# Gated DeltaNet layer of a two-layer decoder trunk: y transposed by DMA, norm weight folded into the output weights, k and v scaled by GpSimd

**Trace summary.** One profiled execution on the slowest core, in us unless ns is written; L12 is line 12 of the kernel. 1 busy time (PEld: TensorE's weight loads), 2 busy tenths in 40 slices (PEclk: granted clock), 3 DMA queues, 4 the chain that ended last, 5 costly groups with the idle time before them and its releaser, 6 DMA issues.

```text
span 1665.7 us, 42618 instructions; the slowest of 8 cores (1657.4 to 1665.7 us)
## 1 busy us (share of the span) xinstructions
PE 1479.2 (89%) x13180; PEld 835.2 (50%) x13372; DVE 1055.9 (63%) x1657; ACT 1033.5 (62%) x2418; POOL 844.6 (51%) x1425
## 2 busy tenths in 40 slices
PE   2579999889989899999988689989999999999997
PEld 2345655555556555565655434444444444444443
DVE  2668888889888888888887526654444444444221
ACT  4869999999999999999999724431111111111211
POOL 5447766667656767667666522334333333332233
PEclk9889999999999999999999989999999999999998
DMA  8533100200000102100003264444432121220242
GB/s 195 100 52 53 27 3 2 28 2 3 2 2 2 28 2 34 21 3 3 2 5 62 40 157 132 130 127 78 75 53 48 31 46 31 47 34 18 101 153 101
DMA packets 33528, 84.70 MB, mean 51 GB/s; under 512 B 3872, under 2 KB 4128, under 8 KB 33312
## 3 DMA queue, kind: packets, MB, share of 16 engines
q0 software_dynamic: 20496, 37.82, 14.6%
q1 hardware_dynamic: 12816, 44.15, 8.3%
HBM read 103.00 MB, written 16.78 MB: 72 GB/s over the span
## 4 chain that ended last, share of the span: by engine, by line
PE 57%; ACT 15%; issue 12%; DVE 7%; POOL 6%; DMA 2%; POOLq 1%; ACTq 0%; DVEq 0%; SPq 0%
PE psum L219 55%; DVE conv L1013 3%; ACT L657 3%; PE psum L220 2%; ACT sc_t L657 2%; POOL xs L1662 2%; ACT X L657 2%; ACT sq L657 1%; DMA wn<-pre_norm_w 1%; ACT conv L657 1%; ACT oj L657 1%; DVE U L1013 1%; ACT vt L657 1%; POOL rk L1412 1%; DVE scrB L1013 1%
## 5 line engine op out<-in xcount | busy, mean ns | idle before, releaser
L1013 DVE SCALAR_TENSOR_TENSOR conv<-psum,gcw,conv 128x512 f32<-128x512 f32 x384 | 285.6, 747 | 18.8 <-ACT conv L657 2.1
L219 PE MATMUL psum<-yT,scwa 128*128 128x512 bf16 x1003 | 223.6, 382 | 2.7 <-ACT yT L980 1.6
L219 PE MATMUL psum<-yT,gw 128*128 128x512 bf16 x1004 | 221.3, 379 | 1.1
L657 ACT ACTIVATE scrB<-psum 128x512 f32<-128x512 f32 x64 | 38.3, 598 | 289.5 <-PE psum L219 289.5
L219 PE MATMUL psum<-hT,yT 128*128 128x512 bf16 x717 | 181.7, 387 | 7.7 <-POOLq L170 2.6
L1013 DVE SCALAR_TENSOR_TENSOR U<-psum,E_l,U 128x512 bf16<-128x512 f32 x192 | 143.5, 747 | 34.6 <-PE psum L219 33.3
L1014 DVE TENSOR_TENSOR sc_cu<-psum,scrA 128x512 f32<-128x512 f32 x64 | 44.3, 692 | 190.7 <-PE psum L219 187.9
L1014 DVE TENSOR_TENSOR Mb<-psum,mask 128x512 bf16<-128x512 f32 x192 | 132.2, 689 | 49.2 <-PE psum L219 45.6
L219 PEld LDWEIGHTS psum<-yT,scwa 128*128 128x128 bf16 x1024 | 100.8, 99 | 123.7 <-issue 5.0
L219 PEld LDWEIGHTS psum<-yT,gw 128*128 128x128 bf16 x1024 | 100.1, 98 | 120.9
L1013 DVE SCALAR_TENSOR_TENSOR sc_t<-sc_cu,sc_cw,sc_t 128x512 f32<-128x512 f32 x128 | 96.2, 752 | 72.9 <-POOL sc_t L1680 66.2
(11 more groups left out here) (170 smaller groups left out, 3438.9 us busy)
## 6 DMA issues: line engine op xcount, KB each, us to landing
xs<-x SPq DMA_DIRECT2D x16, 512.0 KB, 4.4
scwa<-w_sc POOLq DMA_DIRECT2D x32, 256.0 KB, 5.6
mid<-xs SPq DMA_DIRECT2D x16, 512.0 KB, 5.2
xs<-mid SPq DMA_DIRECT2D x16, 512.0 KB, 3.5
gw<-w_sc POOLq DMA_DIRECT2D x32, 256.0 KB, 5.5
out<-xs SPq DMA_DIRECT2D x16, 512.0 KB, 2.6
AQ<-x SPq DMA_DIRECT2D x8, 512.0 KB, 6.4
yT<-x SPq DMA_DIRECT2D x8, 512.0 KB, 6.6
```

What stands on the lines that cost most here:

```text
L219: mm = lambda out, l, r, start=True, stop=True: e.matmul(out, lhsT=l, rhs=r, start=start, stop=stop)
L657: act = lambda out, i, f, **kw: e.activation(out=out, in_=i, func=f, **kw)
L1013: stt = lambda o, a, s, b, op0, op1: e.scalar_tensor_tensor(out=o, in0=a, scalar=s, in1=b, op0=op0, op1=op1)
```

**Old kernel.**

| | us |
|---|---|
| Time, median of 3 runs (lowest to highest) | 1679.27 (1675.47 to 1683.54) |
| The profiled execution's own time | 1667.53 |
| Its span on the slowest core | 1665.7 |
| TensorE busy, share of the span | 1479.2 (89%) |
| VectorE busy | 1055.9 (63%) |
| ScalarE busy | 1033.5 (62%) |
| GpSimd busy | 844.6 (51%) |
| Chain that ended last: PE / ACT / issue / DVE / POOL | 57% / 15% / 12% / 7% / 6% |

**Computes.**

```python
q, k, v = silu(causal_conv4(h @ w_in))            # q, k L2-normed; T = 2048 tokens, 16 value heads of 128
kb, vb  = k * beta, v * beta
u, w    = solve(I + tril(kb k^T * decay, -1), (vb, kb * exp(g)))
v_new   = u - w S;   o = (q * exp(g)) S + (tril(q k^T) * decay) v_new
S       = S * state_decay + (k * exp(g_last - g))^T v_new
y       = rms_norm(o, norm_w) * silu(z)            # over the 128 columns of a head
out     = y @ w_out                                # contraction over 16 heads x 128
```

**Change tried.**

1. The output of a chunk, `yb`, is in two buffers instead of one. TensorE's four transposes of it (`ytr`) and ScalarE's copy out of PSUM with the norm weight as scale (`ycopy`) are gone; the sync engine issues one DMA transpose of 128x512 bf16 per chunk, SBUF to SBUF, each after the one before it has landed. ScalarE's squares of `o` are written to `yb` instead of a tile of their own.
2. The norm weight is multiplied into the 16 tiles of the output weights by VectorE (`fold`, 128x1024 bf16 each), in the last windows.
3. k and v leave PSUM as one ScalarE copy of 768 columns (`kv_copy`) instead of one copy of 256 columns for k and four scaled copies of 128 columns for v. GpSimd scales v in one operation (`vscale`) and k in one instead of four (`kscale`).
4. `qd` is in two buffers.
5. The program order of the pipeline's operations is new on TensorE, ScalarE, VectorE and GpSimd.

```diff
-        qd = gb_("qd", [128, 8, 128], BF16)
+        qd = [gb_(f"qd{i}", [128, 8, 128], BF16) for i in range(2)]
-        ktv = gb_("ktv", [128, 2, 128], BF16)
+        kvt = gb_("kvt", [128, 6, 128], BF16)
-        yb = gb_("yb", [128, 4, 128], BF16)
-        oj = gb_("oj", [128, 4, 128], BF16)
+        yb = [gb_(f"yb{i}", [128, 4, 128], BF16) for i in range(2)]
...
             def vv(n, c):
-                freed(e, ("tr", n, c))
+                e.wait_ge(S("bv"), x + 1)
...
-            def ytr(n, c):
-                b = take(e, ("yt", n, c))
-                e.wait_ge(S("yb"), 2 * n + c + 1)
-                pr = pbank(b).bitcast(BF16)
-                for h in range(4):
-                    m = tr(pr[:, h * 128:(h + 1) * 128], yb[:, h, :])
-                m.then_inc(S("yt_mm"), 1)
...
             def out_proj(l, t):
+                if l == 0:
+                    e.wait_ge(S("yt"), 16 * (49 + t))
...
-                            e.wait_ge(S(f"wo{j // 4}"), 16 * (l + 1))
+                            if l == 0:
+                                e.wait_ge(S("folded"), j // 4 + 1)
+                            else:
+                                e.wait_ge(S(f"wo{j // 4}"), 32)
...
-            def ktv_copy(n, c):
+            def kv_copy(n, c):
                 x = 2 * n + c
                 e.wait_ge(S("tr_mm"), x + 1)
                 e.wait_ge(S("kd"), x)
-                act(ktv[:].rearrange("p a b -> p (a b)"), gbank(("tr", n, c)).bitcast(BF16)[:, 0:256],
-                    AF.Copy).then_inc(S("ktv"), 1)
-
-            def vscale(n, c):
...
-                for h in range(4):
-                    col = 4 * grp(n) + h
-                    i = act(bv[:, 4 * c + h, :], pr[:, (2 + h) * 128:(3 + h) * 128], AF.Copy,
-                            scale=beta[:, chk(n, c), col:col + 1])
-                i.then_inc(gfree(("tr", n, c)), 1)
+                e.wait_ge(S("bv"), x)
+                act(kvt[:].rearrange("p a b -> p (a b)"), gbank(("tr", n, c)).bitcast(BF16)[:, 0:768],
+                    AF.Copy).then_inc(gfree(("tr", n, c)), 1)
...
             def osquare(n, c):
+                if x >= 2:
+                    e.wait_ge(S("yt"), 16 * (x - 1))
...
-            def ycopy(n, c):
...
-                act(yT[:, 4 * grp(n):4 * grp(n) + 4, t0:t0 + 128],
-                    gbank(("yt", n, c)).bitcast(BF16)[:, 0:512].rearrange("p (a b) -> p a b", b=128),
-                    AF.Copy, scale=gnw[:, 0:1]).then_inc(gfree(("yt", n, c)), 1)
...
             def yy(n, c):
-                e.wait_ge(S("yt_mm"), x)
+                if x >= 2:
+                    e.wait_ge(S("yt"), 16 * (x - 1))
...
+            def fold(k):
+                e.wait_ge(S(f"wo{k}"), 16)
+                e.wait_ge(S("gnw2"), 1)
+                for j in range(4 * k, 4 * k + 4):
+                    i = e.tensor_scalar(out=wout0(j), in0=wout0(j), scalar1=gnw[:, 0:1], scalar2=None, op0=ALU.mult)
+                i.then_inc(S("folded"), 1)
...
             def kscale(n, c):
-                for h in range(4):
-                    i = e.tensor_scalar(out=kd[:, 4 * c + h, :], in0=ktv[:, h // 2, :],
-                                        scalar1=kdr[wof(n) % 2][:, cc_(n, c), h:h + 1], scalar2=0.0,
-                                        op0=ALU.mult, op1=ALU.add)
-                i.then_inc(S("kd"), 1)
+                e.tensor_tensor(out=kd[:, 4 * c:4 * c + 4, :].rearrange("p (k h) t -> p k h t", h=2),
+                                in0=kvt[:, 0:2, :].unsqueeze(2).to_broadcast([128, 2, 2, 128]),
+                                in1=kdr[wof(n) % 2][:, cc_(n, c), :].rearrange("p (k h) -> p k h", h=2).unsqueeze(
+                                    3).to_broadcast([128, 2, 2, 128]), op=ALU.mult).then_inc(S("kd"), 1)
+
+            def vscale(n, c):
+                freed(e, ("tr", n, c))
+                if n >= 1:
+                    e.wait_ge(S("v_mm"), 2 * (n - 1) + c + 1)
+                col = 4 * grp(n)
+                e.tensor_tensor(out=bv[:, 4 * c:4 * c + 4, :], in0=kvt[:, 2:6, :],
+                                in1=beta[:, chk(n, c), col:col + 4].unsqueeze(2).to_broadcast([128, 4, 128]),
+                                op=ALU.mult).then_inc(S("bv"), 1)
...
 (sync engine)
+            e.wait_ge(S("gates"), 1)
+            e.wait_ge(S("E_l"), 1)
+            for n in range(NSTEP):
+                for c in range(2):
+                    x, t0 = 2 * n + c, tok(n, c)
+                    e.wait_ge(S("yb"), x + 1)
+                    if x:
+                        e.wait_ge(S("yt"), 16 * x)
+                    e.dma_start_transpose(out=yT[:, 4 * grp(n):4 * grp(n) + 4, t0:t0 + 128],
+                                          in_=yb[x % 2][:].rearrange("p a b -> p (a b)")).then_inc(S("yt"), 16)
             phase_end(e, 1)
```

More of the change, by code:

```diff
@@ L432, in pe_program @@
                 w0, w1, w2, w3 = s, s - 1, s - 2, s - 3
+                if 0 <= w2 < NW:
+                    kk(2 * w2 + 1, 1)
+                if 1 <= w1 < NW:
+                    c_half(8 * w1 + 4, 0)
+                    c_half(8 * w1 + 4, 1)
+                if 0 <= w3 < NW:
+                    s_prod(2 * w3 + 1, 1)
+                if 0 <= w2 < NW:
+                    m_lv(2 * w2, 5)
+                    z_half(2 * w2, 0, 0)
+                    z_half(2 * w2, 0, 1)
+                    ktr(2 * w2, 1)
+                    q_lv(2 * w2, 5)
+                    x_lv(2 * w2, 5)
+                    z_half(2 * w2, 1, 0)
+                    z_half(2 * w2, 1, 1)
+                    m_lv(2 * w2, 6)
+                    x0(2 * w2 + 1)
+                    ks(2 * w2, 0)
                 if 1 <= w1 < NW:
@@ L435, in pe_program @@
                 if 0 <= w2 < NW:
-                    m_lv(2 * w2 + 1, 1)
[L437 to L448, removed]
+                    q_lv(2 * w2, 6)
+                if 1 <= w1 < NW:
+                    css_one(w1, 0)
+                    css_one(w1, 1)
+                    c_half(8 * w1 + 5, 1)
+                if 0 <= w2 < NW:
+                    vv(2 * w2, 0)
+                    m_lv(2 * w2 + 1, 1)
+                    gg(2 * w2, 1)
                 if 1 <= w1 < NW:
@@ L452, in pe_program @@
                     s_prod(2 * w2, 0)
+                    q_lv(2 * w2 + 1, 1)
+                    x_lv(2 * w2 + 1, 1)
+                if 1 <= w1 < NW:
+                    css_one(w1, 2)
+                    css_one(w1, 3)
+                    c_half(8 * w1 + 6, 1)
+                if 0 <= w2 < NW:
+                    m_lv(2 * w2 + 1, 2)
+                    o_prod(2 * w2, 0)
                     q_lv(2 * w2 + 1, 2)
                     x_lv(2 * w2 + 1, 2)
-                    o_prod(2 * w2, 0)
+                    gg(2 * w2 + 1, 0)
+                    ks(2 * w2, 1)
                 if 1 <= w1 < NW:
-                    c_half(8 * w1 + 6, 1)
+                    c_half(8 * w1 + 7, 0)
                 if 0 <= w2 < NW:
                     m_lv(2 * w2 + 1, 3)
-                    ks(2 * w2, 1)
-                if 0 <= w3 < NW:
-                    ytr(2 * w3 + 1, 1)
                 if 1 <= w1 < NW:
-                    c_half(8 * w1 + 7, 0)
                     c_half(8 * w1 + 7, 1)
@@ L474, in pe_program @@
                     m_lv(2 * w2 + 1, 4)
+                    ktr(2 * w2 + 1, 0)
                 if 0 <= w1 < NW:
                     ee(2 * w1, 0, 0)
+                if 0 <= w2 < NW:
+                    q_lv(2 * w2 + 1, 4)
+                    x_lv(2 * w2 + 1, 4)
+                if 0 <= w1 < NW:
                     ee(2 * w1, 0, 1)
[L478 to L481, removed]
                     kk(2 * w1, 0)
                 if 0 <= w2 < NW:
-                    ytr(2 * w2, 0)
+                    s_prod(2 * w2, 1)
                     o_prod(2 * w2, 1)
-                    s_prod(2 * w2, 1)
-                    m_lv(2 * w2 + 1, 5)
                 if 0 <= w1 < NW:
@@ L490, in pe_program @@
                     ee(2 * w1, 1, 1)
+                if 0 <= w2 < NW:
+                    m_lv(2 * w2 + 1, 5)
+                if 0 <= w1 < NW:
                     kk(2 * w1, 1)
                 if 0 <= w2 < NW:
+                    z_half(2 * w2 + 1, 0, 0)
+                    q_lv(2 * w2 + 1, 5)
+                    x_lv(2 * w2 + 1, 5)
                     gg(2 * w2 + 1, 1)
[L494 to L497, removed]
+                    z_half(2 * w2 + 1, 0, 1)
+                    ks(2 * w2 + 1, 0)
                 if 1 <= w0 < NW:
@@ L528, in pe_program @@
                     m_lv(2 * w1, 2)
+                    ee(2 * w1 + 1, 1, 1)
                 if 0 <= w2 < NW:
@@ L541, in pe_program @@
                     c_half(8 * w0 + 2, 1)
+                if 0 <= w2 < NW:
+                    vv(2 * w2 + 1, 1)
                 if 0 <= w1 < NW:
@@ L833, in act_program @@
             act(fl(kd0), f2(gl), AF.Exp).then_inc(S("gc"), 1)
-            for s in range(NW + 3):
-                w0, w1, w2, w3 = s, s - 1, s - 2, s - 3
+            for s in range(NW + 4):
```

(283 more changed lines are left out.)

290 lines of the change are left out of this document (16 added, 274 removed).

**Predicted.** The prediction took ScalarE to bound layer 0's 64 chunks before, and TensorE and VectorE after; 0.9 us less per chunk gives about 58 us, so 1679 - 58 + 4 = 1625 us, range 1580 to 1675.

**Outcome.** Faster: a run takes 2.6% less time than it did.

The changed kernel took 1633.99 us (1632.61 to 1664.66, 4 runs) against 1677.37 us for the kernel before: a ratio of 0.9744 with a 95% interval of 0.9722 to 0.9767, 43 us less. In the run of 1664.66 us the four cores of one die had a lower granted clock; runs like it, which other kernels have too, are left out of the ratios and intervals and move the medians given here by less than 1 us, but for experiment 3, where they were three of five. The profiled execution of the changed kernel has a span of 1631.1 us where that of before has 1665.7, so the traces account for 35 us of it. Why it ran some 10 us longer in the first set no trace shows.

What follows compares the result with a forecast made beforehand.

Steps and rivals of the forecast that it cites:

- ScalarE paces the stage: Layer 0's pipeline before the change: ScalarE, busy 12.9 of 13.3 us per chunk, sets the pace, TensorE close at 12.1.
- ScalarE loses 2.64 us and gains 1.05, net 1.6: Per chunk, ScalarE drops the v, k and y copies, gains one 768-column copy, and falls to 11.3 us.
- TensorE and VectorE at 11.7 us become the limit: Layer 0's pipeline after the change: TensorE loses 0.38 us per chunk, VectorE stays, and both at 11.7 us set the pace.
- 0.7 us of waits are left, 12.4 us per chunk: TensorE and VectorE feed each other through the inversion's levels; with 0.7 us waits a chunk takes 12.4, 0.9 us less.
- GpSimd rises but stays off the limit: Per chunk, GpSimd trades four 375 ns operations for two of about 1.17 us, rising from 8.9 to 9.7 us.
- Folding and last transpose cost 4 us: Pipeline's end: 16 VectorE folding operations in the last windows and the last DMA transpose before the barrier add some 4 us.
- A DMA transpose of 14.5 us would turn the result: Rival: 64 serial DMA transposes at 14.5 us each pace the pipeline, 77 us more, 1756 us; chance of slower 0.14.

Runs made afterwards that it cites:

- experiment 3: Changed kernel with only the path of y put back (TensorE transposes, ScalarE copy, no DMA transposes, nothing folded): 1722.8 us, ratio 1.0337 to the kernel before.

**Why the prediction was right about the size, and which steps missed.**

**The main cause.** The changed kernel takes 1634.0 us for 1677.4 because the 64 chunks of layer 0 pass at 12.64 us each instead of 13.37 in the steady part. The prediction forecast 54 us less; the two sets of timed runs have 43 less, and the two traces 35. Two things make the gain, in the pace in about equal parts when taken in this order: less work on ScalarE, the engine that set the pace (the new work in the old program order ran at 13.02 us per chunk, 1654.7 us beside 1667.3), and the new program order on all engines (a further 0.38 us per chunk, to 12.64). The order is no gain by itself: with the old work, the new order took 1753.6 us, 86 more than the kernel before.

**ScalarE paces the stage: right for the kernel before.** It was busy for 12.98 of the 13.37 us of a chunk. With the old path of k and v put back in the new order ScalarE had 0.60 us more work per chunk, the same idle time, and the pace rose by 0.60 us.

**ScalarE loses 2.64 us and gains 1.05, net 1.6: mis-sized; measured 1.09.** The prediction charged the four scaled copies of v at 4 x 387 ns = 1.55 us. They overlap: the same row had a busy time of 35.6 us for 124 copies, 1.15 us for four. The Trainium skill, page "ScalarE: Activation LUTs", section "What ACT_TABLE_LOAD costs", says that back-to-back activations overlap by about 93 ns. The trace agrees that they do, and by more: four copies took 1.13 us in the timeline, (4 x 387 - 1130) / 3 = 139 ns each. The copy of 768 columns was 0.83 us, not 1.05. That makes 1.15 + 0.38 + 0.72 - 0.83 = 1.42 us less. The rest of the miss is overlap with neighbours of other kinds. Counted from the start of each to the start of ScalarE's next instruction, the four copies of v took 1.01 us per chunk, those of k and y 0.26 and 0.58, and the new copy takes 0.71: 1.14 us less, where 1.09 was measured.

**TensorE and VectorE at 11.7 us become the limit: the step that failed.** Their busy times came out near the forecast (11.65 to 11.81 by core, and 11.56), but ScalarE, forecast at 11.3, stayed the busiest at 11.89. With two of its operations cut short it had 11.26 us of work, 0.63 less; the pace fell by 0.25 us to 12.39, and the time to 1618.7 us. So at the forecast load of ScalarE the forecast pace of 12.4 came out, in the new order; the mis-sized term is what stands between 12.4 and the measured 12.64. What limits the pace at 12.39, where no engine is busy for more than 11.7 us of it, was not tried.

**0.7 us of waits are left, 12.4 us per chunk: near; measured 12.64.** The sum gave nothing for the new order. Work alone, in the old order, moved the pace by 0.35 us, not 0.9; ScalarE's idle time rose from 0.40 to 0.99 us. The total came close because the order, which the prediction left out, gave a further 0.38. The agreement in the sum is in part luck. What in the order gives it is open: TensorE's wait for the bank that the convolution's last tap frees went from 6.8 us in 300 to none, but its waits in all were 19.3 us with either order.

**GpSimd rises but stays off the limit: right.** It is busy 9.26 us per chunk, up from 8.72; the two operations took 1.04 us each, not 1.17, and no wait of TensorE ended with them in the changed kernel.

**Folding and last transpose cost 4 us: near for these two, too little for the tail as a whole.** Without the folding the span was 1.6 us shorter on the slowest core and 2.8 us as a median over the eight. With the new work in the old order TensorE started the output projection 9.6 us behind the last copy of v_new, where the kernel before took 9.3, so the last transpose cost about 0.3 us. But the last seven chunks took 81.1 us for 73.7, and the stretch behind them 716.0 for 714.0, so 9.4 us were given back. The prediction has no term for the remainder. Some 2 us of it are the new order's, which starts the output projection 11.5 us behind the last copy of v_new instead of 9.6. With it goes a lower clock: over the last seven chunks TensorE's granted clock was 0.87 (0.98 in the kernel before), 0.89 without folding, and also 0.89 with the new work in the old order, where these chunks took 78.3 us; with the old work in the new order they took 81.2. So the new work (the folding with it) and the new order each slow these chunks; why TensorE falls to the lower of its two levels (1.2 GHz) more often there was not tried.

**A DMA transpose of 14.5 us would turn the result: it did not happen.** One took 2.4 us from issue to landing as a median. The Trainium skill, page "Advanced Engine Details and Errata", section "X-Bar Transpose (TRN2)", says that they are as fast as regular DMAs; the trace agrees as far as it goes, since these move 128 KB, and plain transfers took, as medians by group, 4.8 us or more for 64 KB, 5.5 to 6.7 us for 256 KB and 2.6 us or more for 512 KB; it has none of 128 KB. The longest took 14.2 us, beside eight weight loads of 256 KB at the pipeline's start, and no engine shows a wait for it; two more, beside the loads of 1 MB of output weights, took 13.3 and 11.8.

**Not in the prediction: y leaves the ring of PSUM banks.** With y's transposes back on TensorE in the new order the kernel took 1722.8 us. ScalarE's extra 0.64 us per chunk does not explain 1.66; TensorE waited 24.5 of 300 us for banks that VectorE frees, a wait that the changed kernel does not have. This holds for the new order and the places chosen for the transposes: in the old order that wait was 7.2 us with the transposes of y and 6.8 without. That it comes from their turn in the ring of four banks is argued, not shown.

**What to carry to other kernels.**

Cost several short operations in a row by their group's busy time, not by count times mean. When work leaves the busiest engine of a pipeline whose other engines are within 10% of it, only a part of it may be gained in the old program order (here 0.35 of 0.95 us per chunk), and the order is worth a second look: here it gave as much again. An operation moved off an engine may matter more for the waits that come with it, as for a shared ring of buffers, than for its duration. Compare the ends of two pipelines at the same chunk and on all cores: single cores differed there by 3 us.

**What the runs showed of the hardware.**

- VectorE and GpSimd slow each other in some forms. A VectorE scale of 128x1024 bf16 in SBUF took 475 to 480 ns with GpSimd idle, and 1258 to 1334 ns while GpSimd worked on two-input operations, which went from 1.04 to 1.22 us themselves. These are GpSimd's, in the changed kernel's timeline, under the folds at 857.64 us:

```profile
858.61 1.22 POOL L1479 TENSOR_TENSOR St<-St,sdec 128x512 f32<-128x512 f32 x1
859.79 1.22 POOL L1456 TENSOR_TENSOR bv<-kvt,beta 128x512 bf16<-128x512 bf16 x1
```

  The Trainium skill, page "GPSIMD Engine Reference", section "Key points", says that GpSimd shares its SBUF interfaces with VectorE and contends with VectorE instructions in a 2-port mode or with two SBUF inputs. The trace agrees that they contend, with 2.6 times the duration for the one and 1.2 times for the other; which of the two conditions the scale meets it does not show. The Trainium skill, page "SBUF — State Buffer", section "SBUF: two separate sides", goes further: whoever starts first holds the port pair for its whole instruction. Here a pair of the two operations passed every 1.18 us (starts at 858.61 and 859.79), less than the sum of their durations alone, 0.48 + 1.04 = 1.52 us, so by the profile's durations they overlapped in part; whether the ports were held for all of a duration it does not show.
- A DMA transpose of 128x512 bf16, SBUF to SBUF, landed after 2.4 us as a median of 64, and after 14.2 us at most, beside eight weight loads of 256 KB.
- A ScalarE copy of 768 bf16 columns out of PSUM took 827 ns where one of 256 took 380.
